# Seventh slot's weights behind the first gather, second routing table behind the first gate and up product

### What is the reference?

```python
g_prob = softmax(xt @ w_group_router + b_group_router)
g_top, g_idx = lax.top_k(g_prob, 1)
e_top, e_idx = lax.top_k(softmax(e_sel), TOP_K)
weights = g_top * (e_top / jnp.sum(e_top, axis=-1, keepdims=True))
...
hg = silu(einsum('td,edh->teh', xt, w_gate)) * einsum('td,edh->teh', xt, w_up)
y = y + einsum('teh,ehd->td', hg * combine, w_down)
```

### What does the change do?

The loads of slot 6's gate and up wait for the first gather; its down weights wait for both parts of the second routing table. `hot_r` (and `hot_w`, allocated behind it) moves from the end of the region of `h` into the place of slot 6's down weights. On TensorE the `hot_x` part of the table moves behind the first gate and up product, the `hot_w` part behind the first down product; VectorE's and ScalarE's parts follow.

```diff
-        hot_r = sb("hot_r", [P, 2, NT, B], at=zone_h + 4 * NT * DX)
+        hot_r = sb("hot_r", [P, 2, NT, B], at=slot_at[6] + 2 * 4 * GW)
         hot_w = sb("hot_w", [P, 2, NT, 2])
...
             sp.wait_ge(rows_out, 16 * NT)
+            sp.wait_ge(xg_in[0], 16)
             load_gate_up(sp, 6)
+            sp.wait_ge(tabx_full, 2)
             load_down(sp, 6)
...
                 if i == 0:
-                    act.wait_ge(xinfo_ready, 1)
+                    act.wait_ge(tabx_full, 2)
...
+            dve.wait_ge(rows_out, 16 * NT)
             step_(slot_hot("t2", hot_r))
...
-            extra_table()
             hidden(0)
-            dve.wait_ge(tabx_full, 2)
-            dve.tensor_copy(wslot[:, :], ps[:, UB + 1, 2 * P:2 * P + 1]).then_inc(ws_ready, 1)
             for i in range(NP):
                 hidden_t(i)
+                if i == 0:
+                    extra_table()
+                    dve.wait_ge(tabx_full, 2)
+                    dve.tensor_copy(wslot[:, :], ps[:, UB + 1, 2 * P:2 * P + 1]).then_inc(ws_ready, 1)
...
             experts_t(0)
+            experts_gate_up(0)
             pe.wait_ge(hotx_ready, 1)
             mm(ps[0:1, UB + 1, P:2 * P], xfc[:, :], ident[:, :], start=True, stop=True)
             table(UB + 1, hot_x, XP, hot_r).then_inc(tabx_full, 1)
-            experts_gate_up(0)
-            pe.wait_ge(hotx_ready, 2)
-            pe.wait_ge(xinfo_ready, 1)
-            table(UB + 1, hot_w, 1, col=2 * P).then_inc(tabx_full, 1)
             experts_t(1)
             for i in range(NP):
...
                 experts_down(i)
                 if i == 0:
+                    pe.wait_ge(hotx_ready, 2)
+                    pe.wait_ge(xinfo_ready, 1)
+                    table(UB + 1, hot_w, 1, col=2 * P).then_inc(tabx_full, 1)
                     experts_t(2)
```

### Where does the old version spend its time?

The page is one execution under the profiler, slowest core; times in us unless marked ns, Lnnn a source line. Parts: engine busy times, 40 slices in busy tenths (PEclk is TensorE's granted clock), DMA queues, the critical chain, the costliest instruction groups (busy, mean ns, idle before and its releaser), DMA issues.

```text
span 861.9 us, 12852 instructions
## 1 busy us (share of the span) xinstructions
PE 799.5 (93%) x5380; PEld 639.3 (74%) x5380; DVE 294.6 (34%) x531; ACT 260.1 (30%) x465; POOL 77.5 (9%) x124
## 2 busy tenths in 40 slices
PE   4999999999999999999999999999999987897784
PEld 3999999999998899999999999986433332332231
DVE  6323254666264451221466544144001000000036
ACT  6215553554401133422322211221323221322112
POOL 2000001000203210000000000112111110110002
PEclk8999999999999999999999999998999998999997
DMA  8421212111516343312315249567999999999973
GB/s 240 136 68 52 96 54 92 50 49 54 167 50 212 131 147 98 95 54 97 98 49 169 89 170 375 199 265 292 338 417 420 420 418 421 415 409 411 392 286 127
DMA packets 73289, 175.05 MB, mean 203 GB/s; under 512 B 12499, under 2 KB 49875, under 8 KB 62934
## 3 DMA queue, kind: packets, MB, share of 16 engines
q1 hardware_dynamic: 66246, 156.11, 49.1%
q0 software_dynamic: 6992, 18.21, 5.7%
HBM read 163.80 MB, written 17.90 MB: 211 GB/s over the span
## 4 chain that ended last, share of the span: by engine, by line
PE 73%; DMA 11%; SPq 9%; DVE 3%; issue 2%; ACT 1%; POOL 0%; POOLq 0%; DVEq 0%; ACTq 0%
PE ps L1715 52%; PE ps L2053 6%; DMA wgu<-w_up 6%; SPq L421 3%; SPq L436 3%; SPq L427 3%; PE ps L2071 3%; DMA y<-moe_results 2%; PE ps L1825 1%; DMA xg<-moe_rows,slots 1%; PE ps L1973 1%; PE ps L1884 1%; PE ps L1731 1%; DMA moe_results<-yb,slotd 1%; PE ps L1733 1%
## 5 line engine op out<-in xcount | busy, mean ns | idle before, releaser
L1715 PE MATMUL ps<-xh,wh 128*128 128x288 f32 x832 | 185.7, 298 | 0.2 <-DVE wl L1125 0.2
L1715 PE MATMUL ps<-xl,wh 128*128 128x288 f32 x832 | 183.1, 295 | 0.0
L1715 PE MATMUL ps<-xh,wl 128*128 128x288 f32 x832 | 183.0, 295 | 0.0
L1125 DVE TENSOR_TENSOR wl<-raw,wh 128x2048 fp32r<-128x2048 f32 x36 | 83.0, 2305 | 175.1 <-ACT wh L778 175.0
L1715 PEld LDWEIGHTS ps<-xh,wh 128*128 128x128 f32 x832 | 135.7, 189 | 4.0 <-issue 3.0
L2053 PE MATMUL ps<-wgu,gx 128*64 128x512 f32 x512 | 120.0, 621 | 18.5 <-DMA wgu<-w_up 18.5
L1715 PEld LDWEIGHTS ps<-xl,wh 128*128 128x128 f32 x832 | 135.7, 189 | 0.0
L1715 PEld LDWEIGHTS ps<-xh,wl 128*128 128x128 f32 x832 | 135.7, 189 | 0.0
L2053 PEld LDWEIGHTS ps<-wgu,gx 128*64 128x64 f32 x512 | 40.1, 143 | 95.6 <-issue 95.4
L778 ACT CAST wh<-raw 128x2048 fp32r<-128x2048 f32 x36 | 68.6, 1906 | 55.0 <-PE ps L1715 30.8
L1610 DVE SCALAR_TENSOR_TENSOR hm<-ps,xg,si 128x256 f32<-128x256 f32 x16 | 7.7, 483 | 200.8 <-ACT si L1047 200.8
(11 more groups left out here) (333 smaller groups left out, 1005.4 us busy)
## 6 DMA issues: line engine op xcount, KB each, us to landing
wd<-w_down SPq DMA_DIRECT2D x32, 1024.0 KB, 20.1
raw<-w_in SPq DMA_DIRECT2D x26, 1024.0 KB, 5.2
wgu<-w_gate SPq DMA_DIRECT2D x22, 1024.0 KB, 18.5
wgu<-w_up SPq DMA_DIRECT2D x22, 1024.0 KB, 22.6
wgu<-w_gate SPq DMA_DIRECT2D x20, 512.0 KB, 11.4
wgu<-w_up SPq DMA_DIRECT2D x20, 512.0 KB, 19.9
raw<-w_gla_out SPq DMA_DIRECT2D x4, 1024.0 KB, 5.1
raw<-w_o SPq DMA_DIRECT2D x4, 1024.0 KB, 5.2
```

The lines of the kernel that those rows point to most:

```text
L1125: tt(wl[par][:, :], raw[par][:, :], wh[par][:, :].bitcast(F32), ALU.subtract).then_inc(lo_ready, 1)
L1715: last.append(mm(out, left(a, k), right(b, k, o), start=k == 0 and n == 0, stop=k == k_tiles - 1 and n == 2))
```

### What were the times without the change?

| what | value |
|---|---|
| median of 3 executions | 862.74 us (859.35 to 865.15) |
| span of the profiled execution | 861.9 us |
| TensorE matmul busy (PE) | 799.5 us, 93% |
| VectorE (DVE) | 294.6 us, 34% |
| ScalarE (ACT) | 260.1 us, 30% |
| moved by DMA in all | 175.05 MB, mean 203 GB/s |
| `w_down` loads, 1024 KB each | 32, median 20.1 us from issue to landing |

### What was predicted before the run?

The weight stream was taken to set the end: an issue shift of 8.8 to 11.1 us, plus 2.5 for a megabyte, less about 1.5, gave about 11 us, taken as 10.5; forecast 873 us, range 866 to 879.

### Did it help?

Run time went up by 1.3%.

| kernel | median us | runs | ratio to the kernel before (95% interval) |
|---|---|---|---|
| before, beside the changed kernel | 861.35 | 4 (859.35 to 865.15) | 1 |
| changed | 873.95 | 4 (872.57 to 875.20) | 1.0133 (1.0105 to 1.0160) |

By the medians the change makes the kernel 12.6 us slower; by the ratio, which is an estimate of its own over the runs, 11.5 us, with an interval from 9.0 to 13.8 us. The profiled execution of the changed kernel took 872.57 us, with a span of 870.7 us.

What follows compares the result with a forecast made beforehand.

Steps and rivals of the forecast that it cites:

- What bounds the kernel: From the first gate and up product on, the expert weight stream sets the end, at about 416 GB/s.
- The early gather gains little: Before slot 6's gathered rows are transposed: keep-awake matmuls hold TensorE until 592.45, so at most 1.7 us is gained.
- The time of the moved table: Second routing table, now after the first down product: ends at 615.0, or 612.7 with the product at full clock.
- the slower sum: Table's end on TensorE without full clock: 592.45 plus 3.82, 9.33, 6.88 and 2.52 gives 615.0.
- The shift of the issue: Issue of slot 6's down weights and later weights, waiting for the second table, moves by 8.8 to 11.1 us.
- The megabyte behind it: One more MB of weights put behind the delayed issue costs 2.5 us at 416 GB/s.
- what comes back: In the later weight stream, a long backlog and early gathers leave fewer thin stretches, returning about 1.5 us.
- The strongest way to the other side: TensorE at full clock through pair 0, table ending near 610, backlog returning most of the hole: about 864 us.
- the hole: Stretch before the next weights' issue at 603.90 in the kernel before, with transfer engines only a fifth busy.

### Why was the prediction right?

**The main cause.** The forecast was 873 us, within 866 to 879, and the changed kernel took 873.95 us against 861.35 for the kernel before, a ratio of 1.0133. It is slower because SyncE's queue stopped at the down weights of slot 6, which now wait for the second routing table, and the refills for experts 7 and 8 stood behind them though their space was free. The weight stream, which sets the end, stood still from about 596 to 611 us. Three runs show it. Such a wait alone, added to the kernel before (for the first down product, so that those weights were issued 18.2 us after the keep-awake matmuls and not 20.7), cost 10.6 us. The changed kernel without the wait, with the table in another place, took 861.58 us, 12.4 us less. The changed kernel with the wait kept, and the same down weights just as late, but the refill issued ahead of them, took 863.40 us, 10.6 us less.

**What bounds the kernel.** The prediction held that from the first gate and up product on the weight stream sets the end, so that the end moves with the first refill and with the bytes put ahead of it. It does. From 680 to 780 us the stream ran at 416 GB/s before and 417 after, and in one profiled execution of each kernel the start of the last down matmul moved with the refill, later or sooner. All are counted from the end of the keep-awake matmuls (which only keep TensorE busy until the gathered rows come), against the kernel before:

| kernel | first refill issued | last down matmul |
|---|---|---|
| changed | 9.7 us later | 11.1 us later |
| before, with such a wait on slot 6's down weights | 7.1 us later | 9.4 us later |
| changed, without that wait | 3.0 us sooner | 3.1 us sooner |
| before, with only the gather wait | 4.6 us sooner | 5.3 us sooner |
| changed, the refill ahead of the waiting weights | 2.9 us sooner | 2.0 us later |

In the first two rows a megabyte stands ahead of the refill, which is 2.5 us at the stream's rate; in the last one it comes 2.5 us of stream later than the rest, and another 2.4 us are not accounted for. The medians lie 0.1 to 3.4 us above these rows. The profiled execution of the kernel before, against which they count, was itself a long one (a span of 861.9 us, where the execution with the kernel's median time has 859.4), and how much of that lies in the experts' part is not known.

**The early gather gains little, as TensorE is held by the keep-awake matmuls.** Right. The gather landed in 4.4 us instead of 8.9, and slot 6's gate and up, which wait for it, were issued at 587.16, but TensorE began its transposes at 589.85, when the keep-awake matmuls were ending. Of the 4.5 us that the gather gained, 2.7 were spent waiting for TensorE. The Trainium skill ("DMA: Bandwidth & Descriptors", section "Queues, rings and completion order") says that a transfer engine takes the queues that have work in turn; the doubled landing time beside the weight stream agrees with it. The gain was put at no more than 1.7 us. The kernel before with the gather wait alone took 859.13 us, 2.1 us less by the medians and 2.8 by the ratio of 0.9968; the interval, 1.3 to 4.2 us, does not exclude 1.7. The sum took up the wait that goes, but not that the gate and up product, once the wait is gone and the table stays where it was, takes 7.09 us instead of 9.33; in the changed kernel, where the table has moved, it took 8.78.

**The time of the moved table.** The prediction added up TensorE's work to 20.3 to 22.6 us from the end of the keep-awake matmuls to the end of the table; it was 20.7. Of the slower sum, the stretch from the transposes to the product took 3.31 us for 3.82, the product 8.78 for 9.33, and the rest with both parts of the table 8.8 (601.94 to 610.71) for 9.4: the `hot_x` part, priced at 2.52 us at a low clock, ran in 1.64 at the full one.

**The shift of the issue.** Forecast 8.8 to 11.1 us, measured 9.3 for the down weights (issued 20.74 us after the keep-awake matmuls, where the first refill of the kernel before was issued at 11.45) and 9.7 for the refill behind them.

**The megabyte behind it, and what comes back.** The megabyte was priced at 2.5 us from the stream's rate; no run isolates it. Against it stood about 1.5 us that a longer backlog of loads was to give back, by fewer thin stretches. The windows view of the 40 us from the first issue on shows about that (the last number is GB/s), in the kernel before and in the changed one:

```profile
603.90:643.90 40.00, 38.44 (x222) 16.12 (x220) 2.88 (x7) 13.22 (x38) 6.11 (x6) 1.00 0.97 379
```

```profile
610.76:650.76 40.00, 37.96 (x186) 15.11 (x188) 3.92 (x13) 13.55 (x39) 6.33 (x7) 1.00 0.99 392
```

The changed kernel moves 392 GB/s against 379, in 40 us 0.5 MB more, which is 1.2 us of the stream. The sum with the measured terms is 9.3 + 2.5 - 1.2, 10.6 us, beside the 10.5 of the forecast. In the profiled pair the last down matmul moved by 11.1 us; the ratio gives 11.5 us and the medians 12.6, and the rest, 0.5 to 2 us, is not explained by a run. That 873 comes within 1 us of the measured 873.95 is luck in part: the forecast started from 862.74 us, and the kernel before took 861.35 beside the changed one.

**The strongest way to the other side** was that TensorE would keep its full clock through the first pair, so that the table would end near 610 and the unbroken backlog would return most of the hole, for about 864 us. The table did end at 610.7, but in an execution whose mixer was 2.4 us shorter; the clock did not hold (0.71 from 595 to 600 us), and of the hole the backlog returned about 1.2 us.

### What carries over to other kernels?

A queue that issues in program order is as late as its earliest wait: before a load is given a new condition, look at what stands behind it, and put loads whose space is already free ahead of it. Here that is worth 10.6 us with every other part of the change kept. A useful part of a change can hide in a bad whole: holding the seventh slot back for the gather, alone, made the kernel 0.3% faster, while the wait that came with borrowing that slot's space for the table cost 12 us.

### What did the runs show of the hardware that was not expected?

At which of its two levels (1.2 and 2.4 GHz) TensorE ran the first gate and up product went with the idle time just ahead of it. In the changed kernel TensorE stood idle for 2.26 us between the transposes and that product, while ScalarE moved the transposed rows. The product began at the full clock and fell to the lower level: the granted clock was 0.71 from 595 to 600 us, and the product took 8.78 us. The two runs that keep the changed kernel's order had the same idle time, a granted clock of 0.66 and 0.72 in that stretch, and a product of 8.70 and 8.78 us. In the kernel before an idle time of 1.69 us ahead of the transposes was followed by a granted clock of 0.57 from 595 to 600 us, and the product took 9.33 us. In the two runs on the kernel before that add only a wait, TensorE stood idle for 0.38 us before the product, with the second table as filler, and for 0.76 us or not at all before the transposes; the granted clock stayed at 1.00, and the same product took 7.09 us.

So the second table, which looks like work in the way of the first product, can also be what keeps TensorE busy while ScalarE moves the rows. With it gone from there the clock fell in all three runs; with it in place the clock held where the gather was not late. What the lower clock costs the whole kernel is not shown by itself: the changed kernel without its wait was 2.5 us slower than the kernel before with the gather wait alone (861.58 against 859.13), and the clock is one of the differences between them.
